# The first retention head of a hybrid decoder kernel: two buffers for scaled rows, one load queue, other engine orders

## The chip, the cores and the metric

The kernel runs on one core of one Trainium2 chip. The core has four compute engines that run their own instruction streams side by side: TensorE (PE in the profile), VectorE (DVE), ScalarE (ACT) and GpSimd (POOL). SyncE (SP) only issues loads and stores. The engines wait for each other by semaphores. The metric is the device time of one execution in microseconds (us), lower is better; a median over several executions is given.

## The reference, cut to what matters

The program is a decoder trunk of two layers over 512 tokens (four row tiles of 128) of width 1024. Each sub-layer is x + RMSNorm(f(RMSNorm(x))). The first sub-layer is retention with four heads:

```python
def retention_mixer(h, w_in, w_out):              # h = rmsnorm(x, g[0])
    proj = h @ w_in                               # q, k: 256 columns a head; v, gate: 512 a head
    q = rotary(q, pos); k = rotary(k, pos) * RET_DK ** -0.5
    inner = (q @ k.T) * decay_mask                # in chunks of 128, with a running state
    y = rms_unit(inner @ v) * silu(gate)          # each head on its own
    return y @ w_out
...
for i in range(2):
    x = x + rmsnorm(mixer(rmsnorm(x, g[0])), g[1])        # retention, then differential attention
    x = x + rmsnorm(swiglu(rmsnorm(x, g[2])), g[3])
```

## The kernel before

Every matrix product is done in near-float32 precision by splitting both operands into a high and a low part: ScalarE copies the operand to a high part (`..._hi`), VectorE subtracts it from the whole to get the low part (`..._lo`), and TensorE adds three matmuls, high*high, high*low and low*high (lines L1870 to L1872 of the profile). A weight unit is 128 x 2048 numbers (1 MB); `w_hi_made`, `w_split` and `w_used` count how many units have their high part, have their low part, and were used by TensorE. There are three slots for split units, taken in turn.

The products of the value and gate columns of a head (and of the feed-forward) are done by a Strassen scheme with seven block products in place of eight: `B11`, `T1`, `T2`, `B21`, `T3`, `B22` and `T4` are its weight forms, each with a left side `A11`, `S1`, `S2`, `A12`, `S3`, `S4`, `A22`. `ret_t` makes a T form on VectorE (a subtraction of two 128 x 2048 tiles), `ret_add` the S forms; `ret_u2`, `ret_u4`, `ret_c22`, `ret_c12` and `ret_c21` add the products up on VectorE. `Q` and `K` are the plain query and key projections (48 matmuls each); a block product has 24 matmuls.

What happens at the start, in the first head (h = 0):

- SyncE loads row tile 0 of x, the identity, weight block B11 in two halves, and B21; then Q (which waits for two scaled rows, `pre_scaled` 2, since Q's raw tile overlays rows 0 and 1 of x), K (overlays rows 2 and 3, waits for four), B12 and B22. The ScalarE queue loads the pre-norm gain, rows 1 to 3 of x, and two small tables, before ScalarE's first compute instruction.
- For each row tile t: ScalarE squares and sums it (`pre_square`, L816), GpSimd makes the reciprocal root (`pre`, L723 and L725), VectorE scales the row into one buffer, `tmp[:, 2, :]` (`pre_scale`, L1270 and L1273; the gain stands in two PSUM banks, spread there by TensorE from `g_pre[0:1]`, L2041), TensorE transposes it with 8 transposes (`turn_rows`, L1916; row 0 at L2049), ScalarE copies the high part from PSUM (`pre_high`, L830) and VectorE makes the low part (`pre_low`, L1246, counted by `h_split`). As there is one buffer, scaling of row t waits until row t-1 has been transposed (`pre_turned`).
- TensorE fills its waiting time with warm-up matmuls on zeros (L2034): 4, then 10 more before the transposes of row 0, then 3. Then it goes: B11 of row 0 (with the transposes of row 1 between its halves), B11 of row 1, B21 of row 0, transposes of row 2, B21 of row 1, transposes of row 3, a small bias product (L2123), and the long chain Q, K, T1, T2, scores, T3, B22, T4, and Q of the next head.
- Once all four rows are split, ScalarE copies two tiles for `A22` (L1071), and VectorE makes S1, S3, S2, S4 and the T forms in a fixed order. GpSimd adds up A11 and A12 (L760) once rows 0 and 1 are split and its four reciprocal roots are made.
- `scores_in` is the product q*k, in two parts: the first part (18 matmuls) fills two PSUM banks; `inner_decay(0, 0)` on VectorE multiplies them by the decay mask and gives the bank free (`inner_first`), and then the second part (6 matmuls) runs in it, which `inner_decay(0, 1)` takes up (`inner_rest`, L1586).

The order on each engine is written out by hand and each engine runs its stream strictly in order. In the last column of the profile, each timeline row that was preceded by idle time says for what the engine waited. Heads 1 to 3 and all that follows keep their order in the change.

Of the kernel before, what the change touches and what calls it, by code (L numbers as in the profile page):

```python
# [13 lines left out]
P = 128  # L14
# [88 lines left out]
WARM = 14  # L103
# [11 lines left out]
def build(nc, A, out):  # L115
# [4 lines left out]
    with ExitStack() as ctx:  # L120
# [363 lines left out]

        def later_row(t, k):

            return turned_rows(0, 2 + t)[:, k:k + 4, :]
# [54 lines left out]
        def _(sp):  # L542
# [5 lines left out]

            def load_ret(h, f):
# [22 lines left out]
                if (h, f) == (0, "B11"):  # L572
                    for half, done in enumerate((first_in, ret_in[0])):
                        sp.dma_start(dst[:, 2 * half:2 * half + 2, :], src[:, 2 * half:2 * half + 2, :]).then_inc(done, 16)
                    return
# [11 lines left out]
            sp.dma_start(x[:, 0, :], A["x"][0, 0:P, :]).then_inc(x_in[0], 16)  # L587
            sp.dma_start(ident[:], A["ident"]).then_inc(const_in, 16)
            load_ret(0, "B11")
            for n, (h, f) in enumerate(RET_LOADS[1:]):  # L590
# [198 lines left out]
        def _(act):  # L789
            act.dma_start(g_pre[0:1, :], A["norm_gains"][0][0:1, :]).then_inc(gpre_in, 16)  # L790
            for t in range(1, ST):
                act.dma_start(x[:, t, :], A["x"][0, t * P:(t + 1) * P, :]).then_inc(x_in[t], 16)
# [186 lines left out]
            nc.scalar.activation(w_hi[0][:, 0:HALF], ret_raw(0, "B11")[:, 0:HALF], ACT.Copy).then_inc(first_hi_made, 1)  # L979
            for half, (turned, done) in enumerate(((first_turned, first_h_hi), (pre_turned, h_hi_made))):  # L980
# [3 lines left out]
            pre_square(0, 1)  # L984
            act.wait_ge(ret_in[0], 16)
            nc.scalar.activation(w_hi[0][:, HALF:UNIT], ret_raw(0, "B11")[:, HALF:UNIT], ACT.Copy).then_inc(w_hi_made, 1)
            pre_high(0, 1)
# [70 lines left out]
            pre_square(0, 2)  # L1058
            copy_first(0, 0)
            copy_first(0, 1)  # L1060
            pre_square(0, 3)
# [4 lines left out]
            pre_high(0, 2)  # L1066
            pre_high(0, 3)
            unit_high(0, "Q")
# [13 lines left out]
            unit_high(0, "T2")  # L1082
            ret_left_high("S3")
            qk_high(0, 1)
            unit_high(0, "T3")
# [150 lines left out]
        def _(dve):  # L1236
# [17 lines left out]
            def pre_scale(c, t):  # L1254
# [3 lines left out]
                if c == 0 and t >= 1:  # L1258
                    dve.wait_ge(pre_turned, t)
# [13 lines left out]
                nc.vector.scalar_tensor_tensor(out=tmp[:, pre_place(c, t), :], in0=x[:, t, :], scalar=rstd[:, 4 + t:5 + t],  # L1273
# [369 lines left out]
            unit_low(0, "B21")  # L1643
            pre_low(0, 2)
            pre_scale(0, 3)
            pre_low(0, 3)
            dve.wait_ge(bias_mm, 1)
            nc.vector.tensor_copy(tmp[0:DIFF_HEADS, 1, 0:640], ps[0:DIFF_HEADS, 6 * BANK:6 * BANK + 640]).then_inc(bias_cp, 1)
            unit_low(0, "Q")
            ret_add("S1")  # L1650
# [3 lines left out]
            for i in range(2):  # L1654
# [3 lines left out]
                                               op0=ALU.mult, op1=ALU.add, accum_out=lam[:, i:i + 1]).then_inc(lam_sum, 1)  # L1658
            ret_add("S3")
# [17 lines left out]
            qk_low(0, 0)  # L1677
            rotate(0, 1)
            ret_left_low("S3")
            qk_low(0, 1)  # L1680
            ret_t(0, "T3")

            for h in range(RET_HEADS):
# [11 lines left out]
                else:  # L1695
                    ret_u2(h)
                    unit_low(h, "T3")
                    inner_decay(h, 0)
                    ret_left_low("S4")
# [167 lines left out]
        def _(pe):  # L1867
# [42 lines left out]
            def turn_rows(c, t):  # L1910
# [4 lines left out]
                for k in range(KT):  # L1915
                    mm = nc.tensor.transpose(rows[:, k, :], tmp[:, pre_place(c, t), k * P:(k + 1) * P], ident[:])  # L1916
# [126 lines left out]
            warm_up(WARM - 4)  # L2043
# [7 lines left out]
            warm_up(3)  # L2051
# [60 lines left out]
            product_rows(0, "B11", "a", 1, True).then_inc(w_used, 1)  # L2112
            pe.wait_ge(ret_p1_copied, 1)
            pe.wait_ge(w_split, unit(0, "B21") + 1 + PRIME)
            product_rows(0, "B21", "a", 0, False)
            turn_rows(0, 2)
            pe.wait_ge(ret_p1_copied, 2)
            product_rows(0, "B21", "a", 1, False).then_inc(w_used, 1)
# [6 lines left out]
            mm.then_inc(bias_mm, 1)  # L2125
            pe.wait_ge(h_split, ST)
# [5 lines left out]
            for h in range(RET_HEADS):  # L2132
# [14 lines left out]
                pe.wait_ge(inner_first, h + 1)  # L2147
                scores_in(h, False)
                if h:
                    pe.wait_ge(ret_p1_copied, 2 * h + 2)  # L2150
                    left_product(h, "B21", "a", False)
                pe.wait_ge(ret_u2_made, h + 1)
                left_product(h, "T3", "b", True)
                pe.wait_ge(ret_u4_made, h + 1)
# [231 lines left out]
```

## Time and profile before

| what | value |
|---|---|
| median of 3 executions | 1358.52 us (1358.26 to 1360.17) |
| the profiled execution's own time | 1360.57 us |
| its span in the profile | 1358.7 us |
| TensorE busy | 1333.3 us (98% of the span) |
| VectorE busy | 898.7 us (66%) |
| ScalarE busy | 556.6 us (41%) |
| GpSimd busy | 89.3 us (7%) |
| loaded and stored | 145.05 MB, mean 107 GB/s |

The span runs from the first to the last instruction of the program; the execution's own time holds 1.87 us more around it. Busy shares are averages over the whole span: what a change at the start is worth is read in the stretch of the start. Times in the rows below are microseconds from the span's start. Matmuls overlap in the pipeline, so the pitch from one start to the next says more than the duration of one.

### The profile page before, as it was taken

To read this page: it belongs to the slowest core of one execution; us is meant where nothing else is said; L and a number is where in the kernel's file an instruction comes from. 1 tells how busy PE (TensorE), PEld (TensorE's weight loads), DVE (VectorE), ACT (ScalarE), POOL (GpSimd) and SP (SyncE) were. 2 spreads that over 40 slices of the span, in tenths; PEclk is the share of its full clock that TensorE was granted. 3 is DMA by queue.
4 is the path that set the end of the run, shared out by engine and by line. 5 is a ranking of instruction groups with operands and counts; after the bars stand their busy time and mean duration, and the time that the engine had idled before them with its cause. 6 is when DMAs were issued, how large, how long until landed. Compare 5 with 4: busy or idle time off the path is not lost. (4 is left out here: it accounts for less than half of the span.)

```text
span 1358.7 us, 19482 instructions
## 1 busy us (share of the span) xinstructions
PE 1333.3 (98%) x8049; PEld 1184.0 (87%) x8049; DVE 898.7 (66%) x952; ACT 556.6 (41%) x684; POOL 89.3 (7%) x132
## 2 busy tenths in 40 slices
PE   8899999999999999999999999999999999999998
PEld 4678888888889899999888898899788999998886
DVE  3887768774347788887334666767578888874343
ACT  4444434444234443443222455456354444443231
POOL 2000000000001000000000211221120000000000
PEclk8899999999999999999999999999999999999999
DMA  5252424216533223323224023223223233313221
GB/s 186 94 186 77 148 70 127 99 55 240 186 109 125 93 94 110 112 91 124 94 93 139 32 72 107 69 78 124 93 85 130 82 109 94 109 60 127 93 93 62
DMA packets 100913, 145.05 MB, mean 107 GB/s; under 512 B 3644, under 2 KB 77628, under 8 KB 100838
## 3 DMA queue, kind: packets, MB, share of 16 engines
q1 hardware_dynamic: 90240, 135.08, 29.7%
q10 hardware_dynamic: 10598, 8.89, 2.0%
q8 instruction: 56, 0.92, 0.3%
q14 instruction: 19, 0.16, 0.0%
HBM read 137.65 MB, written 8.41 MB: 107 GB/s over the span
## 5 line engine op out<-in xcount | busy, mean ns | idle before, releaser
L1246 DVE TENSOR_TENSOR w_lo<-raw,w_hi 128x2048 fp32r<-128x2048 f32 (+1 forms) x69 | 143.4, 2079 | 204.3 <-ACT w_hi L807 168.7
L1870 PE MATMUL ps<-h_hi,w_hi 128*128 128x256 f32 (+1 forms) x688 | 224.8, 327 | 0.4 <-DVE gated L1621 0.4
L1872 PE MATMUL ps<-h_hi,w_lo 128*128 128x256 f32 (+1 forms) x688 | 223.7, 325 | 0.0
L1871 PE MATMUL ps<-h_lo,w_hi 128*128 128x256 f32 (+1 forms) x688 | 223.7, 325 | 0.0
L1870 PE MATMUL ps<-w_hi,act_hi 128*128 128x512 f32 x536 | 209.3, 391 | 1.1 <-ACT tmp L1050 0.8
L1872 PE MATMUL ps<-w_hi,act_lo 128*128 128x512 f32 x536 | 208.7, 389 | 0.0
L1871 PE MATMUL ps<-w_lo,act_hi 128*128 128x512 f32 x536 | 208.6, 389 | 0.0
L807 ACT ACTIVATE w_hi<-raw 128x2048 fp32r<-128x2048 f32 x44 | 84.2, 1913 | 174.5 <-PE ps L1872 171.8
L1870 PEld LDWEIGHTS ps<-h_hi,w_hi 128*128 128x128 f32 x688 | 130.8, 190 | 11.5 <-DVE gated L1621 0.8
L1872 PEld LDWEIGHTS ps<-h_hi,w_lo 128*128 128x128 f32 x688 | 130.8, 190 | 10.9
L1871 PEld LDWEIGHTS ps<-h_lo,w_hi 128*128 128x128 f32 x688 | 130.8, 190 | 10.4
L1870 PEld LDWEIGHTS ps<-w_hi,act_hi 128*128 128x128 f32 x536 | 100.6, 188 | 22.8 <-ACT tmp L1050 1.1
L1872 PEld LDWEIGHTS ps<-w_hi,act_lo 128*128 128x128 f32 x536 | 100.6, 188 | 20.9
L1871 PEld LDWEIGHTS ps<-w_lo,act_hi 128*128 128x128 f32 x536 | 100.6, 188 | 20.6
L908 ACT ACTIVATE w_hi<-w_sum 128x1024 fp32r<-128x1024 f32 x48 | 50.9, 1061 | 121.7 <-DVE w_sum L1396 121.7
L723 POOL TENSOR_TENSOR rstd<-ssq,eps 128x1 f32<-128x1 f32 (+1 forms) x36 | 13.0, 362 | 1093.9 <-ACT junk L816 1093.9
L1870 PE MATMUL ps<-act_hi,w_hi 128*128 128x256 f32 x288 | 81.5, 283 | 0.0
L1871 PE MATMUL ps<-act_lo,w_hi 128*128 128x256 f32 x288 | 81.5, 283 | 0.0
L1872 PE MATMUL ps<-act_hi,w_lo 128*128 128x256 f32 x288 | 81.5, 283 | 0.0
L1870 PE MATMUL ps<-h_hi,spare_hi 128*128 128x256 f32 (+1 forms) x224 | 66.0, 295 | 4.2 <-DVE spare_lo L1246 4.2
L1870 PE MATMUL ps<-spare_hi,h_hi 128*128 128x256 f32 (+1 forms) x208 | 68.2, 328 | 0.0
L1246 DVE TENSOR_TENSOR spare_lo<-raw,spare_hi 128x1024 fp32r<-128x1024 f32 (+1 forms) x43 | 61.5, 1443 | 9.8 <-POOL spare_lo L749 6.2
(264 smaller groups left out, 2963.3 us busy)
## 6 DMA issues: line engine op xcount, KB each, us to landing
raw<-in_ffn_w_down SPq DMA_DIRECT2D x22, 1024.0 KB, 5.0
x<-in_ret_w_in SPq DMA_DIRECT2D x13, 1024.0 KB, 5.2
raw<-in_ffn_w_up SPq DMA_DIRECT2D x24, 512.0 KB, 4.5
raw<-in_ffn_w_gate SPq DMA_DIRECT2D x24, 512.0 KB, 3.7
raw<-in_ret_w_in SPq DMA_DIRECT2D x10, 1024.0 KB, 5.3
raw<-in_ret_w_out SPq DMA_DIRECT2D x8, 1024.0 KB, 4.9
raw<-in_diff_w_in SPq DMA_DIRECT2D x8, 1024.0 KB, 5.7
tmp<-in_ffn_w_gate SPq DMA_DIRECT2D x12, 512.0 KB, 3.8
```

Source lines behind the costliest of these rows:

```text
L723: nc.gpsimd.tensor_tensor(out_ap, mean_sq, eps[:, 0:cols], ALU.add).then_inc(ms_sem, 1)
L807: nc.scalar.activation(high, raw[slot][:, 0:size], ACT.Copy).then_inc(w_hi_made, 1)
L908: nc.scalar.activation(form(l, f)[0], src, ACT.Copy).then_inc(form_hi_made, 1)
L1246: nc.vector.tensor_tensor(out_ap, whole, high.bitcast(F32), ALU.subtract).then_inc(done, 1)
L1870: nc.tensor.matmul(out_ap, a_hi, b_hi, start=start, stop=False, skip_group_check=shared)
L1871: nc.tensor.matmul(out_ap, a_hi, b_lo, start=False, stop=False, skip_group_check=shared)
L1872: return nc.tensor.matmul(out_ap, a_lo, b_hi, start=False, stop=stop, skip_group_check=shared)
```

## The change

Scaled rows 1 and 3 go to `g_pre`, rows 0 and 2 stay in `tmp[:, 2, :]`, so that a scaling waits for the transposes two rows back. All four rows of x are loaded by SyncE's queue, between the weight blocks. Ten warm-up matmuls before the first transposes become three, and three behind them two. In ScalarE's stream the mean squares of rows 1, 2 and 3 each stand one step earlier; the high part of Q stands ahead of row 3's. In VectorE's, row 3 is scaled ahead of row 2's low part, Q's low part and the bias copy stand ahead of row 3's low part, T3 is made before K's rotation, and T3's low part stands at the end. TensorE turns row 2 ahead of B21, row 3 and the bias product between the two B21 rows, and in head 0 the T3 product goes ahead of the second part of the scores.

```diff
-WARM = 14
@@ in build
+        def scaled_row(c, t):
+            return g_pre[:] if c == 0 and t % 2 else tmp[:, pre_place(c, t), :]
@@ SyncE
+            def load_row(t):
+                sp.dma_start(x[:, t, :], A["x"][0, t * P:(t + 1) * P, :]).then_inc(x_in[t], 16)
...
                 if (h, f) == (0, "B11"):
-                    for half, done in enumerate((first_in, ret_in[0])):
-                        sp.dma_start(dst[:, 2 * half:2 * half + 2, :], src[:, 2 * half:2 * half + 2, :]).then_inc(done, 16)
+                    sp.dma_start(dst[:, 0:2, :], src[:, 0:2, :]).then_inc(first_in, 16)
+                    load_row(1)
+                    sp.dma_start(dst[:, 2:4, :], src[:, 2:4, :]).then_inc(ret_in[0], 16)
...
-            sp.dma_start(x[:, 0, :], A["x"][0, 0:P, :]).then_inc(x_in[0], 16)
+            load_row(0)
             sp.dma_start(ident[:], A["ident"]).then_inc(const_in, 16)
             load_ret(0, "B11")
-            for n, (h, f) in enumerate(RET_LOADS[1:]):
+            load_row(2)
+            load_ret(0, "B21")
+            load_row(3)
+            for h, f in RET_LOADS[2:]:
@@ ScalarE
             act.dma_start(g_pre[0:1, :], A["norm_gains"][0][0:1, :]).then_inc(gpre_in, 16)
-            for t in range(1, ST):
-                act.dma_start(x[:, t, :], A["x"][0, t * P:(t + 1) * P, :]).then_inc(x_in[t], 16)
...
             nc.scalar.activation(w_hi[0][:, 0:HALF], ret_raw(0, "B11")[:, 0:HALF], ACT.Copy).then_inc(first_hi_made, 1)
+            pre_square(0, 1)
             for half, (turned, done) in enumerate(((first_turned, first_h_hi), (pre_turned, h_hi_made))):
...
-            pre_square(0, 1)
             act.wait_ge(ret_in[0], 16)
             nc.scalar.activation(w_hi[0][:, HALF:UNIT], ret_raw(0, "B11")[:, HALF:UNIT], ACT.Copy).then_inc(w_hi_made, 1)
+            pre_square(0, 2)
             pre_high(0, 1)
...
             unit_high(0, "B21")
-            pre_square(0, 2)
+            pre_square(0, 3)
             copy_first(0, 0)
             copy_first(0, 1)
-            pre_square(0, 3)
+            pre_high(0, 2)
+            unit_high(0, "Q")
...
-            pre_high(0, 2)
             pre_high(0, 3)
-            unit_high(0, "Q")
...
             unit_high(0, "T2")
+            unit_high(0, "T3")
             ret_left_high("S3")
             qk_high(0, 1)
-            unit_high(0, "T3")
             ret_left_high("S4")
@@ VectorE
-                if c == 0 and t >= 1:
-                    dve.wait_ge(pre_turned, t)
+                if c == 0 and t >= 2:
+                    dve.wait_ge(pre_turned, t - 1)
...
             unit_low(0, "B21")
+            pre_scale(0, 3)
             pre_low(0, 2)
-            pre_scale(0, 3)
-            pre_low(0, 3)
+            unit_low(0, "Q")
             dve.wait_ge(bias_mm, 1)
             nc.vector.tensor_copy(tmp[0:DIFF_HEADS, 1, 0:640], ps[0:DIFF_HEADS, 6 * BANK:6 * BANK + 640]).then_inc(bias_cp, 1)
-            unit_low(0, "Q")
-            ret_add("S1")
+            pre_low(0, 3)
...
+            ret_add("S1")
             ret_add("S3")
...
             qk_low(0, 0)
+            ret_t(0, "T3")
             rotate(0, 1)
             ret_left_low("S3")
             qk_low(0, 1)
-            ret_t(0, "T3")
+            unit_low(0, "T3")
...
                     ret_u2(h)
-                    unit_low(h, "T3")
+                    ret_left_low("S4")
                     inner_decay(h, 0)
-                    ret_left_low("S4")
                     ret_t(h, "T4")
@@ TensorE
-            warm_up(WARM - 4)
+            warm_up(3)
...
-            warm_up(3)
+            warm_up(2)
...
             product_rows(0, "B11", "a", 1, True).then_inc(w_used, 1)
+            turn_rows(0, 2)
             pe.wait_ge(ret_p1_copied, 1)
             pe.wait_ge(w_split, unit(0, "B21") + 1 + PRIME)
             product_rows(0, "B21", "a", 0, False)
-            turn_rows(0, 2)
-            pe.wait_ge(ret_p1_copied, 2)
-            product_rows(0, "B21", "a", 1, False).then_inc(w_used, 1)
             turn_rows(0, 3)
...
+            pe.wait_ge(ret_p1_copied, 2)
+            product_rows(0, "B21", "a", 1, False).then_inc(w_used, 1)
             pe.wait_ge(h_split, ST)
...
-                pe.wait_ge(inner_first, h + 1)
-                scores_in(h, False)
-                if h:
+                else:
+                    pe.wait_ge(inner_first, h + 1)
+                    scores_in(h, False)
                     pe.wait_ge(ret_p1_copied, 2 * h + 2)
                     left_product(h, "B21", "a", False)
                 pe.wait_ge(ret_u2_made, h + 1)
                 left_product(h, "T3", "b", True)
+                if h == 0:
+                    pe.wait_ge(inner_first, 1)
+                    scores_in(h, False)
                 pe.wait_ge(ret_u4_made, h + 1)
```

## Rows read from the trace of the kernel before

**Rows 1.** Windows of TensorE alone: length, busy time (instructions), granted clock share, DMA share, GB/s.
```profile
28.00:29.00 1.00, 1.00 (x4) 0.50 0.23 86
200.00:1350.00 1150.00, 1146.07 (x7251) 1.00 0.31 103
```

**Rows 2.** Timeline of TensorE: start, duration, line, tiles, count, [idle before it and who ended it].
```profile
6.73 4.45 PE L2034 MATMUL ps<-zeros 128*128 128x512 bf16 x10
...
16.18 1.09 PE L1916 MATMUL ps<-ident,tmp 128*128 128x128 f32 x8 [1.36 <-DVE tmp L1273]
...
25.72 0.76 PE L1870 MATMUL ps<-w_hi,h_hi 128*128 128x512 f32 x1 [3.04 <-DVE w_lo L1246]
...
42.47 0.76 PE L1870 MATMUL ps<-h_hi,spare_hi 128*128 128x512 f32 x1 [4.21 <-DVE spare_lo L1246]
...
54.87 0.39 PE L1870 MATMUL ps<-h_hi,w_hi 128*128 128x512 f32 x1
...
65.75 0.39 PE L1870 MATMUL ps<-w_hi,act_hi 128*128 128x512 f32 x1
...
82.93 0.52 PE L1870 MATMUL ps<-qk_hi 128*128 128x256 f32 x1 [3.09 <-DVE tmp L1593]
...
102.22 0.50 PE L1870 MATMUL ps<-h_hi,w_hi 128*128 128x512 f32 x1 [0.40 <-DVE gated L1621]
```

**Rows 3.** Timeline of ScalarE, first 40 us.
```profile
17.31 1.03 ACT L830 ACTIVATE h_hi<-ps 128x1024 fp32r<-128x1024 f32 x1 [2.44 <-PE ps L1916]
18.23 1.91 ACT L999 ACTIVATE w_hi<-raw 128x2048 fp32r<-128x2048 f32 x1
20.04 1.04 ACT L816 ACTIVATE junk<-x 128x1024 bf16<-128x1024 f32 x1
...
39.84 0.59 ACT L1071 ACTIVATE ret_early<-ps 128x512 f32<-128x512 f32 x1
```

**Rows 4.** Timeline of VectorE, the start up to the next head's first product.
```profile
14.85 1.28 DVE L1273 SCALAR_TENSOR_TENSOR tmp<-x,rstd,ps 128x1024 f32<-128x1024 f32 x1 [1.13 <-POOL rstd L725]
...
23.29 2.28 DVE L1246 TENSOR_TENSOR w_lo<-raw,w_hi 128x2048 fp32r<-128x2048 f32 x1
...
38.18 1.23 DVE L1246 TENSOR_TENSOR h_lo<-ps,h_hi 128x1024 fp32r<-128x1024 f32 x1 [2.24 <-ACT h_hi L830]
...
40.05 2.27 DVE L1246 TENSOR_TENSOR spare_lo<-x,spare_hi 128x2048 fp32r<-128x2048 f32 x1
42.25 1.27 DVE L1538 TENSOR_TENSOR act_sum<-ps,ret_early 128x512 f32<-128x512 f32 x2
...
68.90 0.69 DVE L1570 TENSOR_TENSOR tmp<-ps,cs 128x512 f32<-128x512 f32 x1
...
73.85 1.23 DVE L1246 TENSOR_TENSOR qk_lo<-tmp,qk_hi 128x1024 fp32r<-128x1024 f32 x1
74.99 2.29 DVE L1530 TENSOR_TENSOR x<-x 128x2048 f32<-128x2048 f32 x1
...
86.12 0.42 DVE L1586 TENSOR_TENSOR tmp<-ps,decay 128x256 f32<-128x256 f32 x1
...
87.59 2.29 DVE L1246 TENSOR_TENSOR w_lo<-x,w_hi 128x2048 fp32r<-128x2048 f32 x1
...
100.95 1.22 DVE L1621 TENSOR_TENSOR gated<-ps,rv_sum 128x1024 f32<-128x1024 f32 x1
```

**Rows 5.** Timeline of GpSimd.
```profile
24.43 1.19 POOL L723 TENSOR_TENSOR rstd<-ssq,eps 128x1 f32<-128x1 f32 x1 [2.37 <-ACT junk L816]
...
26.21 4.69 POOL L760 TENSOR_TENSOR ret_early<-h_hi,h_lo 128x1024 f32<-128x1024 f32 x2
...
802.88 4.81 POOL L772 TENSOR_TENSOR lg<-lg,stat 128x128 f32<-128x128 f32 x4 [27.24 <-DVE stat L1772]
```

**Rows 6.** Timeline of VectorE, one row 800 us in.
```profile
803.81 2.97 DVE L1246 TENSOR_TENSOR w_lo<-raw,w_hi 128x2048 fp32r<-128x2048 f32 x1 [1.01 <-ACT w_hi L807]
```

**Rows 7.** DMA view of the first 60 us: GB/s in 40 slices of 1.5 us.
```profile
GB/s 0 188 377 358 382 397 398 333 388 78 0 90 367 242 0 11 69 215 314 3 0 0 0 0 74 314 309 16 23 220 407 60 149 407 143 0 0 0 0 0
```

More of the change, by code:

```diff
@@ L1272, in pre_scale @@
                     return
-                nc.vector.scalar_tensor_tensor(out=tmp[:, pre_place(c, t), :], in0=x[:, t, :], scalar=rstd[:, 4 + t:5 + t],
+                nc.vector.scalar_tensor_tensor(out=scaled_row(c, t), in0=x[:, t, :], scalar=rstd[:, 4 + t:5 + t],
                                                in1=g_pre[:] if c else bank(6, 2), op0=ALU.mult, op1=ALU.mult)\
@@ L1915, in turn_rows @@
                 for k in range(KT):
-                    mm = nc.tensor.transpose(rows[:, k, :], tmp[:, pre_place(c, t), k * P:(k + 1) * P], ident[:])
+                    mm = nc.tensor.transpose(rows[:, k, :], scaled_row(c, t)[:, k * P:(k + 1) * P], ident[:])
                 mm.then_inc(pre_turned, 1)
```

## The prediction

> **What bounds the kernel now.** I read the windows first. From 200 to 1350 us TensorE is busy 1146 of 1150 us at full clock [rows 1]; the change touches nothing there, so it is worth only what TensorE waits, or runs at half clock, before the second head. The timeline of TensorE shows where: 3.04 us before B21, 4.21 before Q, 3.09 before the second part of the scores, and 0.40 before Q of the second head at 102.22 [rows 2]. Behind each of the three long waits the matmuls run at the lower clock of 1.2 GHz (granted share 0.50 at 28 us [rows 1]; first matmuls of 0.76 against 0.39 us). What a wait costs in that way: Q takes 54.87 - 42.47 = 12.40 us, while K, with the same 48 matmuls, takes 65.75 - 54.87 = 10.88 (0.227 a matmul), so 1.5 us. From 102.22 on nothing of this kind is left. The sum is therefore the start of Q of the second head, after against before.
>
> The timeline of VectorE says why TensorE waits. B21's low part starts only at 23.29, since it stands behind the scaling of row 2, whose mean square ScalarE takes only at 20.04, behind B21's high part [rows 3, 4]. Row 3 cannot be scaled before row 2 is turned, behind B21 of row 0, and Q's low part comes at 40.05, behind all of row 3.
>
> **The front, with the durations of rows 2 to 5.** Scaling 1.28, 8 transposes 1.09, high part of a row 1.03, low part 1.23, low part of a unit 2.28 (a new one each 2.2 where they follow without a gap), high part of a unit 1.91, mean square 1.04 plus 0.2 to read it, the reciprocal root 0.19 + 0.55 + gaps, 0.85. Times of after are estimates.
> - Warm-ups. Ten took 4.45 us from 6.73, and the transposes of row 0 stood behind them to about 11 us. Three take 1.3, to 8.0. The first scaled half cannot come before the gain is spread, at 6.73, so 7.6; the row is turned by 9.8 at half clock, the first low half stands at 10.2, and with two warm-ups more B11 begins at 10.6.
> - Row 1: its mean square now lies ahead of the high parts of row 0, beside waiting. Scaling at 11.05 (14.85 before), needing no turned row since it has its own buffer. Turned 13.4, high part 14.5, low part 15.75; TensorE starts B11 of row 1 at 15.8 (12 matmuls, to 18.65; before it ended at 25.72 - 3.04 = 22.7).
> - VectorE: scaling of row 2 at 15.7, B21's low part 16.9 to 19.15 (ends 6.4 earlier).
> - GpSimd. Row 3's mean square is ready at 17.4. But the add of 0.19 took 1.19 us at 24.43 and ended at 25.62, right behind VectorE's low part (23.29 + 2.28) [rows 4, 5]; I let it wait for 19.15 here too, so row 3 is scaled 19.85 to 21.1. Row 2's low part: turned 19.75, low part to 22.25.
> - Q: the high part ends at 22.65, so its low part could go 22.7 to 24.95. Now, though, GpSimd's two adds for A11 and A12 (4.69 us [rows 5]) come at 19.8 to 24.55, where before they fell into VectorE's idle time. Whether VectorE waits for them is bounded by two rows: a unit's low part takes 2.28 without and 2.97 beside such a GpSimd group that began just before it [rows 4 to 6]. If it waits only as long as a small operation, 0.7; if for the whole of A12, 1.9. I take 1.9 (24.6 to 26.85), since the 0.69 in rows 6 equals about one of the four small operations (4.81 / 4) and seems to be a wait to the end of it. Behind that the bias copy (the gap from 39.4 to 40.05, 0.7) and row 3's low part, to 28.75.
> - TensorE: B21 of row 0 19.75 to 22.6, row 3 turned 23.7, bias 1.2, B21 of row 1 to 27.55. So Q starts at 28.8 with the wait, 27.6 without. Gain of the front 42.47 - 28.8 = 13.7 us.
>
> The Trainium skill, page "SBUF — State Buffer", section "SBUF: two separate sides", says that VectorE operations with two SBUF inputs and GpSimd operations that read SBUF lock each other out for a whole instruction. By it the Q part waits for A12's end, as taken here; without it the sum would be about 1.9 us better. The 1.19 and the 2.97 agree with it.
>
> **Loads.** All rows go on one queue. About 4.3 MB land by 14.7 us before, on two queues [rows 7]; a single queue alone shows 367 GB/s at 18 to 19.5 us, when only Q's load runs. At that rate from 2 us on, with the slow first slice (188), x1 lands near 7.2, x2 9.7, B21 13, x3 14.3; they are needed at 8, 11.35, 14.4 and 16.2. Q (issued at 12.3, behind x3) lands near 17.5, needed at 20.8; K is issued at 21.1 and not at 36, needed at 30. So the loads cost nothing while the rate holds. Three issues fewer on ScalarE let row 0's mean square start up to 1.3 us earlier; the gain spread hides all but 0.5 of it.
>
> **From Q to the second head.** VectorE sets this stretch. After row 3's low part (before: 38.18 + 1.23 = 39.4) ScalarE copies A22 in 1.1 [rows 3], then S1. So S1 starts at t = 28.75 + 1.2 = 29.95, that is 1.15 behind Q's start; before it was 42.25, 0.2 ahead of it, while Q also ran 1.5 us longer.
> - The chain from S1 to K's rotation is 68.90 - 42.25 = 26.65, less 0.3 (estimate) for the lambda sums, four small operations which no longer lie in it, and 0.1 of waiting. Then T3's making, 2.2, which now comes ahead of the rotation [2.29, rows 4]; then 73.85 + 1.23 - 68.90 = 6.2. The scores may start at t + 34.65 = 64.6. TensorE has done Q, K, T1, T2 (2 x 10.88 + 2 x 5.44 = 32.65) at 61.45. **A new wait of 3.15**, where none was. Both waits of 3.04 and 3.09 were followed by the half clock, so I add 1.6: the first scores (3.2 at full clock: from 65.75 + 2 x 5.44 = 76.63 to 82.93 - 3.09 = 79.84 [rows 2]) end at 69.4.
> - T3's low part and u2 are ready at t + 37.9 = 67.85, so T3 goes at once, 69.4 to 74.9: the old wait of 3.09 for the decay is gone, as the first decay lies under T3. The second scores, six matmuls of half width (6 x 0.114 and the first one's start, 0.75), end at 75.65.
> - But VectorE runs in order, and u4 and B22's low part stand behind `inner_decay(0, 1)`, which waits for the second scores. From 86.12 to the end of B22's low part, 87.59 + 2.29 = 89.88, are 3.76; with the signals, 4.0. Before this lay under T3, now nothing is left to cover it: **a second new wait of 4.0**, to 79.65, again with 1.7 for the clock. B22 ends at 86.8, T4 at 92.2.
> - The chain to c12 (100.95 + 1.22 - 87.59 = 14.6 from B22's low part on) gives 77.35 + 14.6 = 91.95, just ahead. Q of the second head starts at 92.3: 9.9 us earlier than 102.22.
>
> The other moved steps (lambda's loads behind Q's high part, S4's low part, T3's high part) lie in ScalarE's or VectorE's waiting here; loads of the second head wait on parts that all move along. So the span becomes 1348.8, the profiled time 1360.57 - 9.9 = 1350.7; that one lay 2.05 over the median, so the median should be 1358.5 - 10 = **1348.5 us**.
>
> **The rivals.**
> 1. *VectorE gets Q's low part in ahead of A12, or the clock holds in the first new wait.* t is then 28.15, Q starts at 27.6, the first wait is 2.35, about between the 1.36 that left the clock up [rows 2] and the 3.04 that did not. With both, the second head starts at 88.9: a gain of 13.3, 1345.2; with one of them, 1346.6. For it: Q's low part is ready only 0.5 us after A12's start. Chance 0.25.
> 2. *The short warm-up leaves TensorE at 1.2 GHz through the rows.* Before, warm-ups stepped at 0.43 until 11 us; after, matmuls and transposes with small gaps stand there. If B11 and the transposes of row 1 run at half, row 1 is 1.4 late, and if it lasts through row 2, up to 4.5. Time 1350 to 1353. Chance 0.15; against it, the waits of 1.36 in the same stretch did not lower the clock.
> 3. *The single queue is slower than both (the other side).* Up to Q's raw tile 5.3 MB come in one row. From Q to the second head the change costs 102.22 - 42.47 = 59.75 against 92.3 - 28.8 = 63.5, so 3.75. It is slower than before once Q starts after 38.7, that is once Q's tile lands after 34.4: below 5.3 MB / 32.4 us = 165 GB/s. At 150, Q lands at 37.3, starts at 41.6, and the median is 1361.4. The 367 of rows 7 speaks against it. Chance 0.05. The Trainium skill, page "DMA: Bandwidth & Descriptors", section "Issuing engines are not separate DMA queues", says that queues of all engines run on the same 16 DMA engines; by that a single queue loses nothing, and the sum stands.
> 4. *The change does not do what it says for T3:* u2 or T3's low part is late, so that T3 waits as the scores did. It would take 1.5 us more than counted; 0.05, 1350.
>
> **How the numbers follow.** The forecast has 0.5, the rivals 0.25, 0.15, 0.05, 0.05. The range goes from the best of rival 1 (less 0.7) to nearly the worst of rival 2: 1344.5 to 1352.5. The measurement tells 0.2% (2.7 us) from no change; only rival 3 and an unseen stall of 7 us or more come there: faster 0.94, same 0.03, slower 0.03.
>
> **What would show it.** Right: Q starts at 27.5 to 29; a wait of 2 to 3.5 us before the first scores, by VectorE's low part; none ahead of T3; about 4 us before B22; a VectorE low part of Q well over 2.28 or started late beside L760. Wrong: Q starts after 31 (front mis-sized, look at the clock at 11 to 20 us and at x1's landing), or no wait before B22 (then VectorE's order is not what holds it), or a gap in heads 1 to 3 that was not there.

## The result, and the profile after

The changed kernel takes 1353.87 us (median of 6 executions, 1352.77 to 1354.48), the kernel before 1359.39 (6 executions, 1358.26 to 1361.06): ratio 0.9958, interval 0.9945 to 0.9971. It is 0.42% faster: 5.5 us, a bit over half of the 10 us that were forecast, and outside the range. The profiled span fell from 1358.7 to 1352.6 us.

Timeline of TensorE in the changed kernel (start, duration, line, tiles, count, idle before and who ended it):

```profile
8.14 1.92 PE L2057 MATMUL ps<-ident,tmp 128*128 128x128 f32 x8
...
11.56 0.80 PE L1878 MATMUL ps<-w_hi,h_hi 128*128 128x512 f32 x1 [0.65 <-DVE h_lo L1254]
12.15 0.63 PE L1879 MATMUL ps<-w_lo,h_hi 128*128 128x512 f32 x1
...
14.29 1.54 PE L1924 MATMUL ps<-ident,g_pre 128*128 128x128 f32 x8
...
15.89 0.39 PE L1879 MATMUL ps<-w_lo,h_hi 128*128 128x512 f32 x1
...
30.96 0.50 PE L1878 MATMUL ps<-h_hi,spare_hi 128*128 128x512 f32 x1 [1.11 <-DVE h_lo L1254]
...
67.60 0.77 PE L1878 MATMUL ps<-qk_hi 128*128 128x512 f32 x1 [3.66 <-DVE qk_lo L1254]
...
83.66 0.77 PE L1878 MATMUL ps<-w_hi,act_hi 128*128 128x512 f32 x1 [3.90 <-issue]
...
96.20 0.39 PE L1878 MATMUL ps<-h_hi,w_hi 128*128 128x512 f32 x1
```

These answer [rows 2]. "Front" is used below for everything up to Q, "second head" for the first matmul of the second head's Q. The waits of 3.04 and 4.21 us at the front are gone, Q starts at 30.96 and not 42.47. Behind it two new long waits stand, 3.66 before the first scores and 3.90 before B22, where one of 3.09 stood. Q of the second head starts at 96.20 against 102.22: 6.02 us, which is the 6.1 of the span. So 11.5 us came in up to Q and 5.5 went out again between Q and the second head (59.75 us before, 65.24 after). "Issue" as the one who ended the wait of 3.90 only says that no signal of the profile fits; VectorE's rows below show what ended then.

Timeline of VectorE in the changed kernel, to be held beside [rows 4]:

```profile
16.92 1.23 DVE L1254 TENSOR_TENSOR h_lo<-ps,h_hi 128x1024 fp32r<-128x1024 f32 x1 [2.49 <-ACT h_hi L838]
...
19.25 2.28 DVE L1254 TENSOR_TENSOR w_lo<-raw,w_hi 128x2048 fp32r<-128x2048 f32 x1
...
25.00 4.05 DVE L1254 TENSOR_TENSOR spare_lo<-x,spare_hi 128x2048 fp32r<-128x2048 f32 x1 [0.34 <-ACT spare_hi L1008]
...
32.05 1.29 DVE L1546 TENSOR_TENSOR act_sum<-ps,ret_early 128x512 f32<-128x512 f32 x2 [0.87 <-ACT ret_early L1079]
...
35.30 2.29 DVE L1254 TENSOR_TENSOR w_lo<-x,w_hi 128x2048 fp32r<-128x2048 f32 x1 [0.76 <-ACT w_hi L1008]
...
66.23 1.23 DVE L1254 TENSOR_TENSOR qk_lo<-tmp,qk_hi 128x1024 fp32r<-128x1024 f32 x1
...
79.80 0.42 DVE L1594 TENSOR_TENSOR tmp<-ps,decay 128x256 f32<-128x256 f32 x1 [2.67 <-PE ps L1880]
80.14 1.21 DVE L1618 TENSOR_TENSOR gated<-ps,rv_sum 128x1024 f32<-128x1024 f32 x1
81.28 2.28 DVE L1254 TENSOR_TENSOR w_lo<-x,w_hi 128x2048 fp32r<-128x2048 f32 x1
```

Q's low part takes 4.05 us where it took 2.27. The first scores wait for the low part of K's rotation, which ends at 67.46. VectorE idles 2.67 us for the second scores, and only behind their decay come u4 and B22's low part, which ends at 83.56, just ahead of TensorE's 83.66.

Timeline of GpSimd in the changed kernel:

```profile
19.80 1.78 POOL L733 TENSOR_TENSOR rstd<-ssq,eps 128x1 f32<-128x1 f32 x1 [4.71 <-ACT junk L824]
...
22.17 4.72 POOL L770 TENSOR_TENSOR ret_early<-h_hi,h_lo 128x1024 f32<-128x1024 f32 x2
```

Timeline of ScalarE in the changed kernel, three operations on loaded tiles (B11's first half, row 1 of x, K):

```profile
7.85 1.06 ACT L987 ACTIVATE w_hi<-raw 128x1024 fp32r<-128x1024 f32 x1 [2.15 <-DMA raw<-in_ret_w_in]
...
9.15 1.06 ACT L824 ACTIVATE junk<-x 128x1024 bf16<-128x1024 f32 x1 [0.24 <-DMA x<-in_x]
...
33.35 1.92 ACT L1008 ACTIVATE w_hi<-x 128x2048 fp32r<-128x2048 f32 x1 [1.33 <-DMA x<-in_ret_w_in]
```

GpSimd's two adds run from 22.17 to 26.89. Q's low part should have ended at 27.28 and ended at 29.05. B11's first high half, row 1's mean square and K's high part all wait for a load (the idle time in brackets names the DMA).

### The profile page after: what moved, and what is told of

The parts are those of the page before. It is cut to its first block and busy times, and to the rows that moved or that the text cites. A ratio compares the mean times of both kernels' runs of the same rounds, so it can differ in the third digit from the quotient of the medians.

```text
span 1352.6 us, 19465 instructions
## 1 busy us (share of the span) xinstructions
PE 1330.8 (98%) x8041; PEld 1184.0 (88%) x8041; DVE 900.2 (67%) x952; ACT 556.5 (41%) x684; POOL 91.0 (7%) x132
## 5 line engine op out<-in xcount | busy, mean ns | idle before, releaser
L733 POOL TENSOR_TENSOR rstd<-ssq,eps 128x1 f32<-128x1 f32 (+1 forms) x36 | 16.6, 462 | 1085.9 <-ACT junk L824 1085.9
L1879 PE MATMUL ps<-spare_lo,h_hi 128*128 128x256 f32 (+1 forms) x208 | 67.4, 324 | 0.0
```

The source lines that it names most:

```text
L733: nc.gpsimd.tensor_tensor(out_ap, mean_sq, eps[:, 0:cols], ALU.add).then_inc(ms_sem, 1)
L1879: nc.tensor.matmul(out_ap, a_hi, b_lo, start=False, stop=False, skip_group_check=shared)
```

## The experiments

A single profiled execution can mislead here: the same front ran at 1.2 GHz for a stretch in some profiles and at 2.4 GHz in others, and that alone moves a span by up to some 3 us. So distances inside a trace are compared first, and spans only where the fronts are alike. Where a measured time is given without the word median, it is that of one execution, and nothing is concluded from its difference to another time alone.

How the clock is read matters too. These are windows of TensorE in the changed kernel (window, length, busy time and matmuls, granted clock share, DMA share, GB/s):

```profile
13.00:14.00 1.00, 1.00 (x4) 1.00 0.99 377
69.00:71.00 2.00, 2.00 (x7) 0.50 0.51 181
```

At 69 to 71 us the granted share is 0.50 and matmuls of 512 columns take 0.63 us, one every 0.43. At 13 to 14 us they take the same 0.63 and 0.43, yet the share reads 1.00; it reads 1.00 over the first 16 us in the profile of every run. So for the front the lower clock is inferred from these durations, not read from the granted share.

**The order of head 0 undone, all up to Q kept** (the changed kernel with this edit). The diff shows TensorE; VectorE and ScalarE get their old order of T3 and S4 with it:

```diff
-                else:
-                    pe.wait_ge(inner_first, h + 1)
-                    scores_in(h, False)
+                pe.wait_ge(inner_first, h + 1)
+                scores_in(h, False)
+                if h:
                     pe.wait_ge(ret_p1_copied, 2 * h + 2)
                     left_product(h, "B21", "a", False)
...
-                if h == 0:
-                    pe.wait_ge(inner_first, 1)
-                    scores_in(h, False)
```

> The changed kernel with the order of head 0 from T2 to B22 as before (T3 made after K's rotation, second scores ahead of T3); everything up to Q stays changed. Theory: the change gained 11.5 us up to Q and gave 5.4 us back between Q and the second head, since T3's making ahead of the rotation puts off the first scores and since u4 and B22's low part stand behind the second scores. Then Q starts at about 31 as in the changed kernel, the second head some 3.7 us earlier than in it, span about 1348.9 (changed kernel 1352.6, before 1358.7). Rival: the two waits are the price of a front that runs ahead of VectorE whatever the order; then the second head starts at 96 as in the changed kernel, span 1352 to 1353.

Measured: median 1349.82 (ratio to before 0.9926, 0.9910 to 0.9943), span 1348.3. Timeline of TensorE:

```profile
29.94 0.50 PE L1878 MATMUL ps<-h_hi,spare_hi 128*128 128x512 f32 x1 [1.13 <-DVE h_lo L1254]
...
64.73 0.47 PE L1878 MATMUL ps<-qk_hi 128*128 128x512 f32 x1 [1.76 <-DVE qk_lo L1254]
...
72.43 0.39 PE L1878 MATMUL ps<-qk_hi 128*128 128x256 f32 x1 [4.42 <-DVE tmp L1601]
...
91.73 0.50 PE L1878 MATMUL ps<-h_hi,w_hi 128*128 128x512 f32 x1 [0.41 <-DVE gated L1629]
```

From Q to the second head it is 61.79 us against 65.24 in the changed kernel, 3.45 less; 1.0 of the 4.5 us in the start of the second head comes from Q, which starts earlier at the other clock. The theory holds: the new order of head 0 costs the changed kernel 3.5 us in these two profiles. About 1.3 of them hang on the clock behind the wait for the first scores, as the run with four warm-ups below shows. The intervals of the two ratios do not meet.

**The order of head 0 alone, in the kernel before** (the same edit the other way round).

> The kernel before with only the order of head 0 from T2 to B22 changed (T3 made ahead of K's rotation, T3's product ahead of the second scores, T3's low part and S4's swapped). Theory: the scores then wait 0.6 us, the old wait of 3.09 us is gone, a wait of about 3.9 before B22 comes for it, so the second head starts 0 to 1.5 us later than the 102.2 of before, span 1358.7 to 1360. Rival: on its own the new order saves the 3.09 and its half clock, span about 1355.

Measured: median 1360.81 against 1359.47, ratio 1.0006 (0.9996 to 1.0016): no difference that can be told. Timeline of TensorE:

```profile
25.12 0.47 PE L1870 MATMUL ps<-w_hi,h_hi 128*128 128x512 f32 x1 [3.05 <-DVE w_lo L1246]
...
39.02 0.77 PE L1870 MATMUL ps<-h_hi,spare_hi 128*128 128x512 f32 x1 [4.21 <-DVE spare_lo L1246]
...
52.45 0.39 PE L1870 MATMUL ps<-h_hi,w_hi 128*128 128x512 f32 x1
...
87.57 0.47 PE L1870 MATMUL ps<-w_hi,act_hi 128*128 128x512 f32 x1 [3.89 <-issue]
```

The wait of 3.09 is gone and one of 3.89 before B22 has come, as the theory has it; the first scores do not wait, where 0.6 us was expected. The last matmul of the first head starts at 99.95, so from Q to the second head it is about 61.2 us, 1.4 more than the 59.75 of before. But 1.0 of the 1.4 is Q itself, which ran longer at the lower clock here (39.02 to 52.45, 13.43 us, against 12.40); from K on it is only 0.4 more. Whether the old order would have hidden Q's extra microsecond, no run shows.

The span in this profile is 1356.5, under the forecast, and that is the front: the part up to Q is that of the kernel before, yet Q starts at 39.02 and not 42.47. B21 follows on a wait of 3.05 and 3.04 us, but here its first matmul takes 0.47 and in [rows 2] 0.76. Windows of TensorE, first this run, then the kernel before:

```profile
26.00:28.00 2.00, 2.00 (x11) 1.00 0.82 327
26.00:28.00 2.00, 2.00 (x6) 0.50 0.88 350
```

The clock did not fall here. B21 itself starts 0.60 earlier, so the clock makes 2.85 of the 3.45 us. The order, then, costs 0.4 to 1.4 us where VectorE is level with TensorE, and 2.2 to 3.5 where the front runs ahead of VectorE.

**GpSimd's adds behind Q's low part** (changed kernel).

```diff
-            pool.wait_ge(h_split, 2)
+            pool.wait_ge(w_split, unit(0, "Q") + 1 + PRIME)
             for f in ("A11", "A12"):
```

> The changed kernel, with GpSimd's two adds for A11 and A12 waiting until Q's low part is made. Theory: Q's low part takes 2.3 and not 4.05 us, Q starts at about 29.8 (held by B21's end) and not 30.96. But K's tile lands at about 33.3 in both, so K's low part starts at 35.3 as in the changed kernel and the first scores at 67.6: span unchanged within 0.5 (1352.1 to 1352.8). Rival: the lock of VectorE by GpSimd is what the front lost; then all moves by 1.75, span about 1350.9.

Measured: 1352.33, span 1350.4. VectorE's timeline:

```profile
17.30 2.29 DVE L1254 TENSOR_TENSOR w_lo<-raw,w_hi 128x2048 fp32r<-128x2048 f32 x1
...
23.07 2.29 DVE L1254 TENSOR_TENSOR spare_lo<-x,spare_hi 128x2048 fp32r<-128x2048 f32 x1 [0.37 <-ACT spare_hi L1008]
...
27.86 2.42 DVE L1663 CUSTOM_DVE_ANT_0 junk<-tmp 128x64 bf16<-128x64 f32 x1
...
33.65 2.29 DVE L1254 TENSOR_TENSOR w_lo<-x,w_hi 128x2048 fp32r<-128x2048 f32 x1 [0.97 <-ACT w_hi L1008]
```

Q's low part is back at 2.29: what stretched it was GpSimd. A lambda sum of 0.21 takes 2.42 instead, beside the moved adds. From B21's low part to K's low part it is 16.35 us, in the changed kernel 16.05: nothing gained, since K's tile now lands last (ScalarE waits 3.36 us for it) and K's low part with it. The span is 2.2 lower because B21's low part already starts 1.95 earlier, in a front at the full clock that the edit does not touch. The theory holds by the distance, not by the span: 1350.4 lies near the 1350.9 of the rival, but for another reason than the rival's.

**Row 1 of x on the other queue** (changed kernel).

```diff
             act.dma_start(g_pre[0:1, :], A["norm_gains"][0][0:1, :]).then_inc(gpre_in, 16)
+            act.dma_start(x[:, 1, :], A["x"][0, P:2 * P, :]).then_inc(x_in[1], 16)
...
-                    load_row(1)
```

> The changed kernel with row 1 of x loaded through ScalarE's queue right after the gain, as before; rows 0, 2 and 3 stay on SyncE's. Theory: over 3 to 7 us the single queue moves only 273 GB/s where two moved 374, so row 1 lands at 9.1 and not at 7.2 as I had it, and ScalarE's high parts of row 0 wait behind its square; with two queues row 1 lands before 7, the low half of row 0 comes 0.8 to 1.2 us earlier and all behind it, K's issue too; span 1351.3 to 1351.9. Rival: the rate is set by the 16 DMA engines and not by the number of queues, the same bytes land no earlier; B11's half is then later by what row 1 is earlier, and the span is 1352.6.

Measured: 1354.69, span 1352.6. The theory falls, and the time is the rival's. Row 1 no longer waits for its load (it lands at 6.3 us and not 9.1; square at 9.29, no idle time), but B11's first half lands at 8.33 and not 7.85, and ScalarE is as late as before; B11 starts at 11.69 (11.56). Windows of TensorE, whose last column is the rate of all loads, first the changed kernel, then this run:

```profile
3.00:5.00 2.00, 1.90 (x3) 1.00 0.80 267
3.00:5.00 2.00, 2.00 (x4) 1.00 1.00 384
```

So the rival's reason does not hold as it was put: the rate is not the same for both, it rose from 267 to 384 GB/s. The gain went to row 1, while the tile that ScalarE needed first came 0.5 us later. Why a single queue moves less in its first microseconds stays open.

**Cos/sin and decay loaded later** (changed kernel).

```diff
-            act.dma_start(cs[:], A["cos_sin"]).then_inc(cs_in, 16)
-            act.dma_start(decay[:], A["decay"][:, 0:S]).then_inc(decay_in, 16)
             pre_high(0, 3)
...
             act.dma_start(bias_rows, tmp[0:DIFF_HEADS, 1, 0:640]).then_inc(bias_stored, 16)
+            act.dma_start(cs[:], A["cos_sin"]).then_inc(cs_in, 16)
+            act.dma_start(decay[:], A["decay"][:, 0:S]).then_inc(decay_in, 16)
```

> The changed kernel with ScalarE's loads of cos/sin (512 KB) and decay (256 KB) issued behind the bias store and not ahead of row 3's high part. Theory: K's tile took 9.7 us to land since it shared the DMA engines with them; without them it lands 2 us sooner relative to its issue (7 to 8 us), VectorE's wait of 0.76 before K's low part goes, and K's low part starts 2.4 us behind S1 (3.25 in the changed kernel): span 0.8 lower at an equal front. Rival: K's landing is held by its own 1 MB and B12 behind it; still 9 us or more and a wait before K's low part.

Measured: 1353.15, span 1351.3, at a front as in the changed kernel (B11 at 11.56 in both). The DMA view of K's load, with the time from issue to landing last, in the changed kernel and in this run:

```profile
x<-in_ret_w_in SPq DMA_DIRECT2D x1, 1024.0 KB, 9.7
x<-in_ret_w_in SPq DMA_DIRECT2D x1, 1024.0 KB, 7.3
```

K's low part starts at 34.33, 2.40 behind S1 (31.93), without a wait. The theory holds.

**That, and A12's add behind Q's low part.**

```diff
                 hi, lo = left(f)
+                if f == "A12":
+                    pool.wait_ge(w_split, unit(0, "Q") + 1 + PRIME)
                 nc.gpsimd.tensor_tensor(ret_left_sum(f)
```

> The kernel of the run with the later cos/sin and decay loads, with GpSimd's add for A12 (not A11) waiting for Q's low part too. Theory: in the run with GpSimd later Q's low part took 2.29 (4.05 in the changed kernel), but K's tile, landing last, hid the gain. With both taken away, Q's low part takes 2.3, row 3's low part ends 1.8 us earlier after the start of B21's low part than in the changed kernel (there 30.90 - 19.25 = 11.65, here 9.9), and K's low part starts 14 us after B21's low part and not 16.05: span 2 lower at an equal front, about 1350.6, or 1348.7 where the front is warm. Rival: something else holds K's low part; 16 again.

Measured: 1349.32, span 1347.4. VectorE's timeline:

```profile
17.86 2.28 DVE L1256 TENSOR_TENSOR w_lo<-raw,w_hi 128x2048 fp32r<-128x2048 f32 x1
...
23.61 2.29 DVE L1256 TENSOR_TENSOR spare_lo<-x,spare_hi 128x2048 fp32r<-128x2048 f32 x1 [0.35 <-ACT spare_hi L1010]
...
31.32 2.29 DVE L1256 TENSOR_TENSOR w_lo<-x,w_hi 128x2048 fp32r<-128x2048 f32 x1
```

From B21's low part to K's low part it is now 13.46 us: 15.22 with the loads alone, 16.05 in the changed kernel. The 14 of the forecast is met. The lock (VectorE waiting for GpSimd's add) is worth 1.76 and the late tile 0.83, and the lock only once the tile is no longer later than it.

**Four warm-ups behind the transposes of row 0 and not two** (changed kernel; `warm_up(2)` becomes `warm_up(4)`).

> The changed kernel with four warm-up matmuls and not two behind the transposes of row 0; they end where B11 starts in the changed kernel. Theory: in the profile of the changed kernel B11 and the transposes of row 1 ran at 1.2 GHz to 15.6 us, in others of the same front (GpSimd later) at 2.4 GHz, 1.9 us earlier; which it is depends on how TensorE's work before lies. Two more warm-ups fill the wait of 0.65 to 1.15 us ahead of B11, so it runs warm more often: median 0.5 to 1.5 us under the 1353.9 of the changed kernel. Rival: the clock comes when it comes; the median stays within 0.5, or is 0.4 later since the warm-ups delay B11.

Measured: median 1353.01, ratio 0.9944 (0.9928 to 0.9961), span 1350.2. In the profile B11 runs at the full clock (first matmul 0.50 at 11.83), and row 1's low part starts 3.98 us behind B11, against 5.36 in the changed kernel. The ratio is 0.14% under the changed kernel's, but the intervals overlap: not shown by the times that it helps. In the two later runs with four warm-ups B11 ran at the full clock too. Timeline of TensorE:

```profile
29.86 0.50 PE L1878 MATMUL ps<-h_hi,spare_hi 128*128 128x512 f32 x1 [1.14 <-DVE h_lo L1254]
...
66.85 0.47 PE L1878 MATMUL ps<-qk_hi 128*128 128x512 f32 x1 [3.73 <-DVE qk_lo L1254]
...
93.80 0.39 PE L1878 MATMUL ps<-h_hi,w_hi 128*128 128x512 f32 x1
```

Head 0 has the new order here, and its first scores ran at 2.4 GHz (granted share 1.00 from 67 to 73 us, where the changed kernel has 0.50). From Q to the second head it is 63.94 us: 1.3 less than the 65.24 of the changed kernel, and still 2.15 more than the 61.79 with the old order. That 2.15 is what the order costs when the clock holds behind the first wait.

**u4 and B22's low part ahead of the second decay** (changed kernel).

```diff
-                inner_decay(h, 1)
+                if h:
+                    inner_decay(h, 1)
                 ret_u4(h)
                 unit_low(h, "B22")
+                if h == 0:
+                    inner_decay(h, 1)
```

> The changed kernel with VectorE making u4 and B22's low part ahead of the second decay in head 0. Theory: the wait of 3.90 before B22 is VectorE's order and nothing else; u4 and the low part then lie under T3, B22 starts within 1 us of the second scores. But the chain to c22 stays (inner low, v low, T4's low), so a new wait of 2 to 2.5 us comes before T4, and the second head starts only 1.2 to 1.6 us earlier than in the changed kernel. Rival: B22 waits for something else (its tile, ScalarE), and the 3.9 stay.

Measured: 1353.8, span 1351.9. Timeline of TensorE:

```profile
68.15 0.76 PE L1881 MATMUL ps<-qk_hi 128*128 128x512 f32 x1 [3.77 <-DVE qk_lo L1254]
...
81.15 0.47 PE L1881 MATMUL ps<-w_hi,act_hi 128*128 128x512 f32 x1 [0.78 <-issue]
...
89.04 0.50 PE L1881 MATMUL ps<-spare_hi,h_hi 128*128 128x512 f32 x1 [2.19 <-DVE gated L1624]
...
95.40 0.50 PE L1881 MATMUL ps<-h_hi,w_hi 128*128 128x512 f32 x1 [0.62 <-DVE gated L1629]
```

The wait before B22 falls from 3.90 to 0.78, and 2.19 come before T4, behind c22, with 0.62 more before the next head. From the scores to the second head it is 27.25 us, 1.35 less than the 28.60 of the changed kernel. The 3.90 was VectorE's order; but most of it only stood in for the chain behind.

**All that helped, together**: the old order of head 0, later cos/sin and decay, A12 behind Q's low part, four warm-ups.

> The changed kernel with all that helped: head 0 in its old order from T2 on, cos/sin and decay loaded later, A12's add behind Q's low part, four warm-ups. Theory: the gains add up, as they lie at different places: against the run with the old tail (span 1348.3) K's low part starts 13.5 to 14 and not 16.2 us behind B21's, so 2.2 less: span 1346, median about 1347.5. Rival: VectorE's chain does not matter there, TensorE is late by its own work; span stays at 1348.

Measured: median 1347.13, ratio 0.9905 (0.9888 to 0.9922), span 1345.1. The gains add up as expected, to within 1 us. VectorE's timeline shows where it still waits for ScalarE:

```profile
41.54 2.29 DVE L1256 TENSOR_TENSOR w_lo<-raw,w_hi 128x2048 fp32r<-128x2048 f32 x1 [2.04 <-ACT w_hi L1010]
...
51.80 2.29 DVE L1256 TENSOR_TENSOR spare_lo<-raw,spare_hi 128x2048 fp32r<-128x2048 f32 x1 [0.91 <-ACT spare_hi L1010]
```

**And VectorE's waiting times in head 0 filled**, on top of that. The core of the edit:

```diff
             ret_add("S3")
-            unit_low(0, "K")
             ret_add("S2")
...
             ret_t(0, "T1")
+            unit_low(0, "K")
             unit_low(0, "T1")
+            ret_left_low("S2")
...
             ret_t(0, "T2")
-            ret_left_low("S2")
+            ret_t(0, "T3")
             unit_low(0, "T2")
...
             qk_low(0, 1)
-            ret_t(0, "T3")
+            unit_low(0, "T3")
...
                     ret_u2(h)
-                    unit_low(h, "T3")
                     inner_decay(h, 0)
                     ret_left_low("S4")
-                    ret_t(h, "T4")
                 inner_decay(h, 1)
                 ret_u4(h)
                 unit_low(h, "B22")
+                if h == 0:
+                    ret_t(h, "T4")
```

> The combined kernel, with VectorE's waiting times in head 0 filled: K's low part is made while ScalarE copies T1 (a wait of 2.04), T3 is made while it copies T2 (0.91 and S2's low part), the first decay is done ahead of S4's low part and with T3's low part already made, T4 is made behind B22's low part. Theory: VectorE's chain sets this stretch; 2.0 go from it ahead of the first scores, which then do not wait, and T3 and B22 wait 1 to 2 us each; the second head starts at 85 to 87, span 1342 to 1343.5. Rival: the old T3 wait of 4.4 us only moves to the sums behind it (c22, c12), and the span stays within 1 us of the combined kernel.

Measured: median 1343.76 (1343.32 to 1345.77), ratio 0.9884 (0.9867 to 0.9900), span 1341.7. Timeline of TensorE:

```profile
39.33 0.47 PE L1881 MATMUL ps<-h_hi,w_hi 128*128 128x512 f32 x1 [0.24 <-DVE w_lo L1256]
...
65.86 0.39 PE L1881 MATMUL ps<-qk_hi 128*128 128x256 f32 x1 [1.44 <-DVE tmp L1603]
...
78.82 0.50 PE L1881 MATMUL ps<-spare_hi,h_hi 128*128 128x512 f32 x1 [1.07 <-DVE gated L1626]
...
85.17 0.50 PE L1881 MATMUL ps<-h_hi,w_hi 128*128 128x512 f32 x1 [0.62 <-DVE gated L1631]
```

The theory holds, but for B22, which does not wait at all. No wait is longer than 1.44 us, and the second head starts at 85.17, 17 us ahead of the kernel before. This version beats both, by 1.2% on the kernel before.

## Why the prediction missed

The sum ended in one number, the start of the second head: 92.3 forecast, 96.20 measured. Four terms of the sum were mis-sized: the landing of the first loads, the clock in the front, the landing of K, and the clock behind the first new wait. The 3.9 us lie in three places.

| | forecast | measured | off |
|---|---|---|---|
| S1 starts (end of the front) | 29.95 | 32.05 | 2.1 |
| from S1 to the first scores | 34.65 | 35.55 | 0.9 |
| from the first scores to the second head | 27.7 | 28.60 | 0.9 |

**The front, 2.1 us.** The order of events was right: scaling, turning and splitting follow each other as worked out, row 3's reciprocal root waits for B21's low part (1.78 us for 0.19), and Q starts behind row 3's low part. Failed first is the term "Loads". Row 1 was to land at 7.2 and be no obstacle, and B11's first half, which lies ahead of it in the queue, before that. B11's first half landed at 7.85, after ScalarE had waited 2.15 us for it, and row 1 only at 9.1, so its square started at 9.15; the first low half of row 0, behind both on ScalarE, came at 10.81 and not at about 9.6. I took 367 GB/s of a load running alone and the early slices of two queues; the single queue moved 267 GB/s over 3 to 5 us and 280 over 5 to 7. This was rival 3's mechanism at a mild size. The run with row 1 on the other queue shows that moving it back does not help, as B11's first half is then later. So what missed is the landing time of the first tiles; the choice of one queue for row 1 cost nothing that shows.

Then the clock. I let B11 of row 0 and the transposes of row 1 run at full speed from 11 us on; in the profile they ran at 1.2 GHz until 15.6, by their durations (0.63 and 1.54 us against 0.39 and 1.09). That was rival 2, given 0.15. By the profiles with and without it, row 1's low part comes 5.36 or 3.98 us behind B11: 1.4 us. With 1.0 for B11's late start this makes the 2.4 by which row 1's low part was late. Of the seven profiles of this front with two warm-ups four had it and three had not, of three with four warm-ups none had it; so the order alone does not fix this part of the time, and its cause is not shown. Q started at 30.96, at the edge of the 31 that the prediction had named as the sign of a mis-sized front.

**GpSimd and VectorE.** The step that was chosen between two bounds was right. Q's low part was lengthened by 1.78 us (4.05 against 2.27): it ended at 29.05, 2.16 us behind the end of GpSimd's second add (26.89). Forecast were 1.9 for the whole of A12. The page "SBUF — State Buffer" of the Trainium skill, section "SBUF: two separate sides", has VectorE operations with two SBUF inputs and GpSimd's reads of SBUF lock each other out for a whole instruction; the trace agrees, both ways: 1.78 us for GpSimd's 0.19 beside VectorE, 4.05 for VectorE's 2.27 beside GpSimd, and 2.29 once the adds were moved.

**From S1 to the scores, 0.9 us.** Failed is the step "K is issued at 21.1, needed at 30", where I gave K's load the time of a load alone. It was issued at 23.55 and took 9.7 us, until 33.25. Lambda, cos/sin and decay had been issued by ScalarE from 22.14 to 23.50, just ahead of it; before the change K was issued at 35.97, after they had landed (29.0). The run with those loads later brings it to 7.3 us and the chain to 34.7 (31.93 to 66.63), the 34.65 of the forecast. I had checked arrival times for all loads but counted contention for none behind the first 15 us.

**From the scores on, 0.9 us.** Both new waits were forecast with their causes and nearly their sizes, 3.15 and 4.0 against 3.66 and 3.90, and the runs with the old order and with u4 first confirm both causes. What was mis-sized is the clock behind the first wait: the first scores took from 67.60 to 73.37, 5.77 us against 3.2, so 2.6 and not the 1.6 that I took from Q's 1.5. Even that is one profile's size: with four warm-ups the same wait of 3.7 us cost nothing in clock.

The other moved steps that were costed at nothing cost nothing visible, and heads 1 to 3 kept their pace. The median is 5.4 us over the forecast. Besides the 3.9 us, 0.9 lies in the reference: the median of the kernel before is 1359.39 over six executions, not 1358.5 over three. Another 0.6 comes from the two profiled executions, which lay 1.2 and 0.6 us over their medians.

What the prediction did not do with its own sum is as telling: it found 3.75 us that the stretch from Q on would give back and took them as part of one package. Measured apart, all but the order gives 9.7 us (1359.47 to 1349.82) and the order in the kernel before about zero; together they give 5.5. All but the order would have been the better change.

## What to carry to other kernels

When a change makes an early stage faster, write down which engine sets the stage behind it, and how far ahead of it the fast one may run: here 11.5 us of front were worth 6, because VectorE's chain from S1 on was already 1.8 us behind TensorE (the wait with the old order), and the reordering put another operation of 2.2 us, T3's making, ahead of the scores, though it gained nothing at the old timing either. In an engine that runs strictly in order, ask of every instruction that waits what stands behind it: a decay of 0.42 us held up 3.4 us of work that needed nothing of it. Waiting times of an engine that sets the pace (here 2.04 and 0.91 us while ScalarE copied) are the first place for work that has to be done anyway; filling them, with the last low part ahead of its need, was worth 3.4 us.

## What the runs showed of the hardware

The clock after a wait is not fixed by the wait's length. A wait of 3.04 us was followed by matmuls at 1.2 GHz in the kernel before, one of 3.05 at the same place by matmuls at 2.4 GHz with the same front (granted share 0.50 against 1.00 at 26 to 28 us), and this moved Q by 2.85 us, as much as separates the fastest and the slowest execution of the kernel before (1358.26 and 1361.06). At the first scores, waits of 3.66 and 3.77 us brought the lower clock, while one of 3.73 in the run with four warm-ups did not. The first matmul alone does not tell: B22 in the run of the order alone began with one of 0.47 us, but the granted share was 0.50 from 89 to 91 us and the product took 7.16 us, where 24 matmuls at the full clock take 5.44. A difference of under 3 us between single profiles of two fronts is therefore no finding here until the clock's rows are held beside each other.

A single load queue moved less than two in its first microseconds (212 to 310 GB/s over 3 to 5 us in nine profiles, 267 in the changed kernel's, against 385 before and 384 with row 1 on the other queue), and as much from 7 us on (389 GB/s in the changed kernel, 387 before). The page "DMA: Bandwidth & Descriptors" of the Trainium skill, section "Issuing engines are not separate DMA queues", says that loads started by several engines run on the same 16 DMA engines, and that starting them on several engines only saves the time of issuing. For the start of this kernel the measured rates differ, though the kernel's time with row 1 on the other queue did not.

A small VectorE operation can take a long time beside a GpSimd add: with the adds moved, a lambda sum of 64 columns took 2.42 us in place of 0.21 and ended with the second add, while the bias copy and row 3's low part just before it, which read PSUM, took their usual 0.81 and 1.20 us beside the same adds.
